# The rows of each 1 MB weight chunk in another order in HBM, and a load that reads them so

## The diff under test

The host lays the 128 rows of each chunk in another order: row 32d + a of the chunk in HBM holds what partition 4a + d shall have (a from 0 to 31, d from 0 to 3). So the first rows of all 32 groups of four partitions come first, then their second ones, and so on. The load reads the chunk through a view in three dimensions, (a, d, n), so that each partition receives the same 8 KB as before. Sizes, slots, order of the chunks, semaphores and all other loads are as they were.

```diff
-            sp.dma_start(ring[load % RING][:, :], weights_d[load]).then_inc(s_ring[load % RING], 16)
+            rows = weights_d[load].rearrange("(d a) n -> a d n", d=4)
+            sp.dma_start(ring[load % RING][:, :], rows).then_inc(s_ring[load % RING], 16)
...
     weights = np.stack([matrices[w][0][matrices[w][1] * group + r] for w, group, r in ORDER])
     assert weights.shape[0] == CHUNKS
+
+    weights = weights.reshape(CHUNKS, P // 4, 4, CHUNK).transpose(0, 2, 1, 3).reshape(CHUNKS, P, CHUNK)
```

## The program it belongs to

```python
hn = rms_norm(h, mix_norm_g)
proj = hn @ w_in                                   # 2048 x 3072
ya = einsum(pool(proj[..., :1024]), pool_w) * pool_scale
cv = depthwise_conv(xa * sigmoid(xg))              # xa, xg: the rest of proj
yb = silu(layer_norm(cv)) @ conv_pw_w + conv_pw_b  # 1024 x 1024
h = h + concatenate([ya, yb], -1) @ w_out          # 2048 x 2048
xn = rms_norm(h, ffn_norm_g)
q = xn @ wq                                        # 2048 x 2048
# per token and head: the 16 best of 128 x 128 key pairs -> expert_idx, gate
u = take(down, expert_idx); hidden = einsum("rd,rhkd->rhk", xn, u)
v = take(up, expert_idx);   out = einsum("rhk,rhkd->rd", gate * gelu(hidden), v)
h = rms_norm(h + out, final_norm_g)
```

## Baseline

| what | value |
|---|---|
| time, median of 3 runs | 399.14 us (399.04 to 400.53) |
| span of the profiled execution, slowest core | 398.6 us |
| spans of the 8 cores | 395.2 to 398.6 us |
| PE, DVE, ACT, POOL busy | 293.8, 137.0, 118.9, 123.4 us |
| HBM read | 132.83 MB, 334 GB/s over the span |
| weight chunks | 60 loads of 1024 KB, 33.6 us from issue to landing (median) |
| gathers of up rows, gathers of down rows | 35 issues, 32 issues |

### Profiler output for the unedited kernel

One profiled execution on the slowest core, in us unless ns is written; L12 is line 12 of the kernel. 1 busy time (PEld: TensorE's weight loads), 2 busy tenths in 40 slices (PEclk: granted clock), 3 DMA queues, 4 the chain that ended last, 5 costly groups with the idle time before them and its releaser, 6 DMA issues.

```text
span 398.6 us, 5747 instructions; the slowest of 8 cores (395.2 to 398.6 us)
## 1 busy us (share of the span) xinstructions
PE 293.8 (74%) x1970; PEld 110.7 (28%) x1970; DVE 137.0 (34%) x223; ACT 118.9 (30%) x241; POOL 123.4 (31%) x141
## 2 busy tenths in 40 slices
PE   0399875779779567668525274988889999989865
PEld 0133322236223012024004131122222344345422
DVE  0500544600100012205222859999998110020001
ACT  0202201001500123010001026789988646520001
POOL 0000000024000000000584027889888764516400
PEclk9999998989755688556555655589999969999999
DMA  7999999999999999999999999999999999999991
GB/s 188 327 344 341 339 337 346 340 345 320 331 343 334 343 342 344 344 344 326 321 319 347 340 341 340 341 344 337 307 335 313 344 345 335 341 344 330 334 305 67
DMA packets 18927, 129.61 MB, mean 325 GB/s; under 512 B 2599, under 2 KB 2983, under 8 KB 3367
## 3 DMA queue, kind: packets, MB, share of 16 engines
q1 hardware_dynamic: 9074, 65.22, 48.8%
q0 software_dynamic: 9392, 63.26, 47.2%
q10 hardware_dynamic: 434, 0.76, 0.7%
HBM read 132.83 MB, written 0.26 MB: 334 GB/s over the span
## 4 chain that ended last, share of the span: by engine, by line
PE 28%; SPq 28%; DMA 24%; issue 7%; DVE 5%; ACT 5%; POOL 2%; another core or an unknown queue 1%; POOLq 0%; ACTq 0%; DVEq 0%
SPq L313 25%; DMA ring<-in_weights 19%; PE ps L809 10%; PE ps L791 6%; DMA ring<-in_up,index 5%; ACT same L545 4%; PE ps L586 3%; PE ps L835 2%; SPq L317 2%; DVE ring L1068 2%; PE ps L820 1%; POOL ring L409 1%; PE ps L794 1%; PE ps L838 1%; PE ps L610 1%
## 5 line engine op out<-in xcount | busy, mean ns | idle before, releaser
L413 POOL DMA_INDIRECT ring<-in_down,index x32 | 48.2, 1507 | 125.4 <-PE ps L586 93.1
L545 ACT ACTIVATE same<-ps,small 128x1024 f32<-128x1024 f32 (+7 forms) x80 | 76.5, 962 | 30.5 <-PE ps L791 24.3
L1068 DVE SCALAR_TENSOR_TENSOR ring<-ring,xrep 128x2048 f32<-128x2048 f32 x32 | 71.4, 2287 | 15.5 <-DMA ring<-in_down,index 12.9
L586 PE MATMUL ps<-ring,hg 128*64 128x512 f32 x192 | 51.3, 669 | 29.4 <-DVE fold_rep L890 16.7
L809 PE MATMUL ps<-same,spread 128*32 128x512 f32 (+3 forms) x288 | 56.5, 641 | 3.4 <-DVE spread L1077 3.3
L409 POOL DMA_INDIRECT ring<-in_up,index_up x31 | 38.4, 1240 | 22.2 <-PE ps L838 11.5
L586 PE MATMUL ps<-ring,xg 128*32 128x512 f32 x128 | 28.8, 971 | 22.2 <-DMA ring<-in_weights 22.2
L791 PE MATMUL ps<-code 32*128 32x512 bf16 (+3 forms) x144 | 35.0, 414 | 9.4 <-ACT same L545 7.6
L835 PE MATMUL ps<-ring,spread 128*32 128x384 f32 x248 | 34.5, 529 | 5.2 <-DMA ring<-in_up,index_up 5.2
L586 PEld LDWEIGHTS ps<-ring,hg 128*64 128x64 f32 x192 | 14.5, 149 | 58.3 <-issue 58.0
L586 PE MATMUL ps<-ring,mix 128*32 128x512 f32 x128 | 23.6, 831 | 9.4 <-DMA ring<-in_weights 9.3
(11 more groups left out here) (173 smaller groups left out, 273.7 us busy)
## 6 DMA issues: line engine op xcount, KB each, us to landing
ring<-in_weights SPq DMA_DIRECT2D x60, 1024.0 KB, 33.6
pool_w<-in_pool_w SPq DMA_DIRECT2D x1, 1024.0 KB, 36.6
keys<-in_keys SPq DMA_DIRECT2D x1, 1024.0 KB, 33.9
hT<-in_hT ACTq DMA_DIRECT2D x1, 512.0 KB, 9.2
ring<-in_down,index POOLq DMA_INDIRECT x32, 35.0
ring<-in_up,index_up POOLq DMA_INDIRECT x31, 21.4
out<-out_sb SPq DMA_DIRECT2D x1, 192.0 KB, 2.1
vec<-in_vec ACTq DMA_DIRECT2D x1, 160.0 KB, 12.7
```

What stands on the lines that cost most here:

```text
L413: nc.gpsimd.indirect_dma_start(rows[:, :], None, down_d, bass.IndirectOffsetOnAxis(ap=index[:, i:i + 1], axis=0)).then_inc(s_rows[load % R ...
L545: nc.scalar.activation(same[n % len(same)][:, lo - h * SPLIT:hi - h * SPLIT], seen.rearrange("p a c -> p (a c)")[:, lo - h * SPLIT:hi - h ...
L586: m = matmul(ps[part:part + width, bank, :], stationary[:, k0 + k, :], ring[c % RING][:, k * COLS:(k + 1) * COLS], start=(r == 0 and k * w ...
L1068: v_.scalar_tensor_tensor(out=rows, in0=rows, scalar=1.0, in1=xrep[:], op0=ALU.mult, op1=ALU.mult, accum_out=hidden[:, i:i + 1]).then_inc( ...
```

## A guess before measuring

The prediction took the kernel to be bound by its DMA traffic at the 60 weight chunks. Its one term, 62.9 MB x 0.00 us, summed to no change: 399.0 us, range 393.5 to 404.5.

## On the chip

New time over old: 0.9972, so close to no change.

| | before | after |
|---|---|---|
| time, median of 20 runs each, us | 399.50 (398.23 to 401.71) | 398.49 (397.39 to 399.82) |
| ratio, 95% interval | | 0.9972 (0.9960 to 0.9983) |
| spans of the 8 cores in the profiled execution, us | 395.2 to 398.6 | 394.7 to 396.4 |

The changed kernel is 1.0 us faster by the medians and 1.1 us by the ratio (0.28% of 399.5). That is less than half a per cent, but the interval of the ratio doesn't reach 1.

What follows compares the result with a forecast made beforehand.

Steps and rivals of the forecast that it cites:

- The kernel is bound by DMA where the change acts: At the 60 weight chunks the 16 DMA engines are busy in nearly every slice, at about 340 GB/s.
- The price of a megabyte: Weight chunk loads: scattered rows of 8 KB cost what rows in sequence cost, so 62.9 MB x 0.00 us.
- Issuing stays hidden: Weight load issues: even if the three-dimensional source doubled the shortest issue of 0.38 us, it would still hide.
- A loss from rows 256 KB apart: Weight chunks: rows fall on the same part of memory, 3% on 187.6 us, giving 404.8 us; chance of slower 0.23.
- The opposite case: Weight chunks: engines reading near rows exceed 340 GB/s, gaining 1 to 2% of 187.6 us; chance of faster 0.29.

## Review

### Why the prediction was right in the time and wrong in one term

The main cause: the 60 weight loads stream slightly faster in the new layout, by up to 1.0 us in about 190, and since the DMA engines are busy from start to end this comes off the end. With the weights streamed three times more ahead of the kernel, the old layout took 960.2 us and the new one 956.2: 4.0 us over four passes, 1.0 us for each. In the steady part of that stream the gain was smaller, 1.75 us over 170 chunks, or 0.6 us for each 60. The change in the kernel measured 1.0 us by the medians (399.50 to 398.49) and 1.1 by the ratio (0.9972, 0.9960 to 0.9983).

The prediction said 399.0 us, range 393.5 to 404.5, from a sum of no change. A range of 11 us holds a missed term of 1 us easily, so that the time came out as said confirms the binding to DMA and the small size of any effect, but not the term of zero.

- **The kernel is bound by DMA where the change acts: right.** The DMA share is 1.00 in the stage of the weights. With the new layout on 44 of the 60 chunks, and the start as before, the kernel took 398.19 us against 398.90 (0.9976, 0.9963 to 0.9988), 0.7 us less, about 44/60 of the whole gain. Nothing swallowed it behind, since the gathers keep the same engines busy.
- **The price of a megabyte is the same in any order, so the term is 0.00 us: wrong, by about 1.0 us.** The prediction compared the chunks (2.98 us per MB) with gathers of scattered rows (2.97) and concluded that order isn't priced. What the equality shows is narrower: the old order was no better than a scattered one. It doesn't show that no order is better than both. The old order looks like a sequence in the source, but the 16 DMA engines, all busy at a share of 1.00, serve these loads together, so it needn't be read as one; that is argued, not measured.
- **Issuing stays hidden though the form is slower: right.** The shortest issue rose from 384 to 540 ns, and the median stayed at 2.51 us. With the new form, and the rows in the old order with 256 B of space behind every four, the long stream took 959.7 us against 960.2, so the slower issue costs nothing in the whole time. In its steady part that stream was 1.0 us behind the old one (527.2 against 526.2 us for 170 chunks); whether the form or the space did that wasn't separated.
- **A loss from rows 256 KB apart: it did not come.** The new order is the faster one. The 404.8 us that the prediction gave for it also lay just outside of its own range.
- **The opposite case, engines that read rows near each other, was named with 1 to 2%, 395.4 to 397.3 us: the right direction, too large by a factor of two or more.** Over the weight stage it was at most 0.5% (1.0 of 188 us), and 0.3% in the steady part of the long stream. That near rows are the reason isn't shown.
- **What the prediction didn't see:** the new form delays the first weight packets, so that the activations hT land 4.0 us after their issue instead of 9.0. It gained nothing that could be measured: with chunk 0 alone in the new order and form hT landed after 3.6 us and the kernel took 398.66 us against 398.90 (0.9995, 0.9979 to 1.0011), in the mean of the cores 0.1 us less with a standard error of 0.1. In the changed kernel TensorE starts 2.9 us earlier (after 13.5 us instead of 16.4, mean of 8 cores) and then waits 4.1 us longer for chunks (51.9 us instead of 47.8), so the lead is lost again.

Why this order is faster is not shown. The records give no addresses and don't say which engine moved which row. That neighbouring engines now read neighbouring rows is a reading that the layout allows, argued from a page: the Trainium skill, DMA: Bandwidth & Descriptors, section The descriptor swizzle, has each engine serve groups of four partitions. By that, an estimate from the page, engines next to each other start a chunk 8 KB apart in HBM in the new layout, and 32 KB apart in the old; no run here shows it. The same page of the Trainium skill, in Latency and other measured facts, tells of copies between HBM tensors whose rows lie 512 KB apart and which ran at 207 GB/s; the rows here are 256 KB apart within a group of four partitions, and this stream kept 342 GB/s, so no such loss appears at this layout. Three things stay open. Order and form weren't parted without the 256 B of space, so a gain of the form that the space takes away again isn't excluded. In the kernel itself the form in the old order gained 0.7 us (0.9983, 0.9970 to 0.9995), for which the long stream gives hardly a reason (0.5 us in four passes); whether that is the 256 B of space, the form or chance wasn't separated. And of the 4.0 us of the long stream, the bytes moved between 30 and 550 us account for 0.27% (mean of 8 cores), or 1.4 us. 3.0 us are there when the extra laps end, 1.2 of them only in the last 10 chunks, and why the last landings gain more than the stream before them isn't shown.

### What to carry to other kernels

When a kernel is bound by its stream from HBM, the order of the rows at the source is a free parameter with a small effect, here 0.3 to 0.5% of the stream, and equal rates of two patterns don't prove that a third one has the same. An effect of that size is measured by repeating the stream by itself: 1 us in 400 was at the edge of a 20-run comparison, 4 us in 960 parted the two layouts in 6 runs each. Here an input that landed 5 us earlier gained nothing that could be measured (0.9995, 0.9979 to 1.0011), as the same DMA engines set the end.

### What the runs showed that was not expected

- The load in three dimensions takes longer to issue (647 against 384 ns for the first one, 540 against 384 for the shortest), and the first packets of the SyncE queue started 1.8 us after those of ScalarE's, where they had been 0.8 us ahead. Which of two queues gets the DMA engines first at the start can hang on the form of one load: with chunk 0 alone in the new order and form, hT landed after 3.6 us, as with all 60.
- Of the 8 KB packets in a saturated stream at least half take 309 ns, or 26.5 GB/s for an engine (8192 B over 309 ns), 424 for 16, while the mean of 381 to 385 ns gives the 340 that are seen. The difference is made by slower packets, 1% of them at 0.9 to 1.0 us or more, and that tail differs with the layout (99th percentile 964 ns in the old one, 911 in the new, 1011 with the new form, the old order and the space).
